# A two-layer hybrid backbone on eight cores: twelve conditioning chunks ahead of the first layer against four, with the scan's set-up split around the first projection

**Profile.** How to read it: one execution, slowest core, us unless ns; L and a number is a source line. 1 busy time by engine, 2 the same in 40 slices (tenths; PEclk the granted TensorE clock), 3 DMA queues, 4 the chain that set the end, 5 groups by cost and what they waited for, 6 DMA issues and landing times.

```text
span 2085.9 us, 25410 instructions; the slowest of 8 cores (2060.4 to 2085.9 us)
## 1 busy us (share of the span) xinstructions
PE 1611.4 (77%) x7766; PEld 723.2 (35%) x7766; DVE 1035.6 (50%) x1876; ACT 906.7 (43%) x1305; POOL 493.8 (24%) x634
## 2 busy tenths in 40 slices
PE   0043668687659899979999976767788899999995
PEld 0043223233323334434444432323332334444442
DVE  2533646376743346575453556456653355332334
ACT  0100327687667834030202135877787923112023
POOL 2243431066541110022222104046541000000000
PEclk9999988899989999989999989989999999999997
DMA  9755164334454260342225255121131052222302
GB/s 187 164 98 101 38 133 76 91 63 85 92 100 88 67 131 11 56 94 52 66 57 98 84 164 78 52 65 46 60 91 52 1 121 40 42 41 48 60 15 121
DMA packets 90724, 163.14 MB, mean 78 GB/s; under 512 B 35952, under 2 KB 55024, under 8 KB 84320
## 3 DMA queue, kind: packets, MB, share of 16 engines
q0 software_dynamic: 37232, 76.11, 22.7%
q1 hardware_dynamic: 53360, 85.40, 12.5%
HBM read 195.55 MB, written 42.01 MB: 114 GB/s over the span
## 4 chain that ended last, share of the span: by engine, by line
PE 54%; DVE 14%; DMA 10%; issue 7%; ACT 7%; SPq 5%; POOL 2%; DVEq 0%; ACTq 0%; POOLq 0%
PE pp L1824 15%; PE pp L1800 14%; PE pp L1395 5%; PE pp L1416 4%; DVE Qr L747 3%; PE pp L1778 3%; PE pp L1154 3%; DMA Xr<-tab_dr 3%; SPq L1726 2%; DMA prm_dr<-Qr 2%; PE pp L1504 2%; DMA ndgv<-Kr 1%; PE pp L927 1%; DVE Hr L637 1%; DMA h_sb<-h 1%
## 5 line engine op out<-in xcount | busy, mean ns | idle before, releaser
L1429 ACT ACTIVATE Xr<-pp 128x1024 bf16<-128x1024 f32 x416 | 413.9, 1024 | 131.3 <-PE pp L1395 127.5
L1800 PE MATMUL pp<-Hr,Vr 128*128 128x512 bf16 x1536 | 342.6, 383 | 5.4 <-DVE Xr L1833 5.4
L1824 PE MATMUL pp<-Kr,Vr 128*128 128x512 bf16 x1536 | 339.7, 383 | 0.0
L1416 PE MATMUL pp<-Xr,Vr 128*128 128x512 bf16 (+1 forms) x896 | 264.4, 377 | 44.5 <-DVE Xr L1538 44.4
L1395 PE MATMUL pp<-Qr,Kr 128*128 128x512 bf16 (+1 forms) x896 | 260.6, 379 | 43.8 <-ACT Xr L1429 29.1
L1810 ACT ACTIVATE Vr<-pp 128x512 bf16<-128x512 f32 x192 | 113.5, 598 | 358.8 <-PE pp L1800 350.8
L1833 DVE SCALAR_TENSOR_TENSOR Xr<-pp,mod_sb,Xr 128x512 f32<-128x512 f32 x192 | 142.4, 750 | 155.2 <-PE pp L1824 154.0
L1800 PEld LDWEIGHTS pp<-Hr,Vr 128*128 128x128 bf16 x1536 | 151.3, 99 | 189.3 <-issue 14.0
L1824 PEld LDWEIGHTS pp<-Kr,Vr 128*128 128x128 bf16 x1536 | 151.2, 99 | 183.5 <-issue 6.3
L1816 DVE TENSOR_TENSOR Kr<-Vr 128x512 bf16<-128x512 bf16 x192 | 81.9, 440 | 197.6 <-ACT Vr L1810 197.0
L1154 PE MATMUL pp<-Hr,Xr 128*128 128x512 bf16 x480 | 128.5, 420 | 28.9 <-DVE Vr L1117 15.1
(11 more groups left out here) (196 smaller groups left out, 2052.3 us busy)
## 6 DMA issues: line engine op xcount, KB each, us to landing
Vr<-w POOLq DMA_DIRECT2D x32, 1024.0 KB, 10.6
Vr<-wada POOLq DMA_DIRECT2D x12, 1024.0 KB, 22.6
Xr<-xT SPq DMA_DIRECT2D x6, 2048.0 KB, 25.8
Ur<-wada POOLq DMA_DIRECT2D x48, 256.0 KB, 4.5
Xr<-prm_dr SPq DMA_DIRECT2D x16, 512.0 KB, 3.7
Xr<-tab_dr SPq DMA_DIRECT2D x16, 384.0 KB, 4.5
xpark<-Xr SPq DMA_DIRECT2D x3, 2048.0 KB, 6.3
Xr<-xpark SPq DMA_DIRECT2D x3, 2048.0 KB, 10.1
```

The source lines that it names most:

```text
L1416: ins = pe.matmul(bank(obank(u, e))[:, qc], lhsT=V4[:, vt, h["v"], 64 * e:64 * e + 128], rhs=pT[i % 3][:, at:at + n], start=(k == 0 and j ...
L1429: act.activation(out=pT[i % 3], in_=PP[i % 2][:, :], func=AF.Exp, scale=UNITS[u][1]["sc"]).then_inc(*a_ex.mark((l, i)))
L1800: ins = pe.matmul(bank(b), lhsT=W1V[n % 4][:, c, m0:m0 + 128], rhs=Ht[:, c, g * 512:(g + 1) * 512], start=(c == 0), stop=(c == 7))
L1824: ins = pe.matmul(bank(b), lhsT=W2V[2 + j // 4][:, j % 4, f * 128:(f + 1) * 128], rhs=aT[:, j, g * 512:(g + 1) * 512], start=(j == 0), sto ...
```

**Starting point.**

| what | us |
|---|---|
| median of three runs (2088.1 to 2097.85) | 2090.46 |
| the profiled execution, its own time | 2086.96 |
| span of its slowest core (core 3) | 2085.9 |
| TensorE busy in that span | 1611.4 (77%) |
| DVE, ScalarE, GpSimd busy | 1035.6, 906.7, 493.8 |

**Computes.**

```python
def adaln(cond, p):
    return jax.nn.silu(cond.astype(F32)) @ p['w_ada'] + p['b_ada']      # 1024 -> 6 x 1024, per layer

def layer(x, mod, p, lam_init, ctx, angs):
    sh1, sc1, g1, sh2, sc2, g2 = jnp.split(mod.astype(x.dtype), N_MOD, axis=-1)
    h = rmsnorm(x, p['norm1_g']) * (1.0 + sc1) + sh1
    mix, st = token_mixers(h, p, lam_init, ctx, angs)    # differential, GQA and latent attention, S5 scan; one output projection
    x = x + g1 * mix
    h = rmsnorm(x, p['norm2_g']) * (1.0 + sc2) + sh2
    x = x + g2 * sq_relu_mlp(h, p)
    return x, st
...
    a_bar = jnp.exp(lam * dt)                            # in ssm_scan: its tables depend on the weights alone
    b_bar = ((a_bar - 1.0) / lam)[..., None] * lax.complex(b_re.astype(F32), b_im.astype(F32))
```

**Modification.** Four of the twelve conditioning chunks (the shift and scale of layer 0's first norm) stay ahead of the layer. The other 32 tiles of layer 0 and the first 16 of layer 1 are done in the attention of layer 0, the last 32 of layer 1 in the attention of layer 1. Two batches of the set-up come before the first projection, the third and fourth between groups of its early part. The input projection takes the tiles of keys first; only what writes queries waits for the clearing. The values' second copy goes from DVE to ScalarE. In the attention the scan's parameters of step gp + 2 are asked for ahead of the stores of step gp. The weight tiles of the input projection are reordered on the host to match.

```diff
-TILES = ("cq6", "cq7", "ckv", "gk", "gq0", "gq1", "dk0", "dk1", "dq0", "dq1")
+TILES = ("dk0", "dk1", "gk", "ckv", "cq6", "cq7", "gq0", "gq1", "dq0", "dq1")
...
-            return max(end_of(("y", x[1] - 2, 1)), end_of(("HT", x[1] - 2, 1)), end_of(("yg", x[1] - 2))) + 6.0
+            return max(end_of(("y", x[1] - 2, 1)), end_of(("HT", x[1] - 2, 1)), end_of(("yg", x[1] - 3)) if x[1] > 2 else 0.0) + 8.0
         if x[0] == "ygT":
-            return end_of(("yg", 7)) + 8.0
+            return end_of(("yg", 7)) + 12.0
         if x[0] == "tile":
-            return end_of(("adai", x[1])) + 5.0
+            return end_of(("adai", x[1])) + 6.0
...
+    ADA = [[(0, n) for n in range(16, 48)] + [(1, n) for n in range(16)], [(1, n) for n in range(16, 48)]]
+
+    def pe_ada_tile(w_tile, ps, first):
...
             for w in sACT.new((pe_in, (l, "v", k, g)), *([(d_vst[k], (l, n - 4))] if g else [])):
                 act.wait_ge(*w)
-            act.copy(vst[k], bank((6 * g + 2 + k) % 4)[:, 0:384]).then_inc(*a_in.mark((l, "v", k, g)))
-
-    def dve_early(l, g):
-        for k in range(4):
-            for w in sDVE.new((a_in, (l, "v", k, g))):
-                dve.wait_ge(*w)
-            kt = 4 + 4 * g + k
-            ps = bank((6 * g + 2 + k) % 4)
-            dve.tensor_copy(V5[:, kt, 0:2, 0:3:2, :], ps[:, 0:256].rearrange("p (r a d) -> p r a d", r=2, a=2))
-            dve.tensor_copy(V5[:, kt, 2:4, 0:3:2, :], ps[:, 256:384].rearrange("p (r d) -> p r d", r=2).unsqueeze(2)
-                            .to_broadcast([128, 2, 2, 64])).then_inc(*v_in.mark((l, "v", k, g)))
+            act.copy(vst[k], ps[:, 0:384]).then_inc(*a_in.mark((l, "vs", k, g)))
+            act.copy(V5[:, kt, 0:2, 0:3:2, :], ps[:, 0:256].rearrange("p (r a d) -> p r a d", r=2, a=2))
+            act.copy(V5[:, kt, 2:4, 0:3:2, :], ps[:, 256:384].rearrange("p (r d) -> p r d", r=2).unsqueeze(2)
+                     .to_broadcast([128, 2, 2, 64])).then_inc(*a_in.mark((l, "v", k, g)))
...
-        for w in sACT.new((v_h, nrm_no("n1", l, 2, 7)), (g_sb, (l, "zero")), *([(d_park, 2)] if l else [])):
+        for w in sACT.new((v_h, nrm_no("n1", l, 2, 7)), *([(d_park, 2)] if l else [])):
...
-                for w in sACT.new(ev_from(l, st, t, g), *(VOUT(l) if st in ("EVK20", "EVK31") else [])):
+                for w in sACT.new(ev_from(l, st, t, g), *(VOUT(l) if st in ("EVK20", "EVK31") else []),
+                                  *([(g_sb, (l, "zero"))] if t in QUERIES else [])):
...
         for n in range(4):
             tile(n)
+        if l == 0:
+            for st in batch(3, "prod") + ["zero"]:
+                pool_build(0, st)
         pool.dma_start(out=ckvp, in_=pckv_d[l]).then_inc(*d_ckvp.mark(l))
...
+    def pool_ada_tile(l, n):
+        tl, t = ADA[l][n]
+        for w in sPOOL.new((pe_ada, ADA[l][n - 2]) if n >= 2 else (d_ud, (l, 1))):
+            pool.wait_ge(*w)
+        pool.dma_start(out=adab[n % 2], in_=wada_d[tl, t]).then_inc(*d_ada[n % 2].mark((l, n)))
...
         params(1)
         for gp in range(8):
+            if gp + 2 < 8:
+                for w in sSP.new((pe_ax, (l, "y", gp, 1)), (v_ax, (l, "HT", gp, 1))):
+                    sp.wait_ge(*w)
+                params(gp + 2)
             for w in sSP.new((g_ax, (l, "yg", gp))):
                 sp.wait_ge(*w)
             i, g0 = gp // 4, (2 * gp) % 8
             for s in range(8):
                 sp.dma_start(out=y_dr[l % 2, i, g0 * 16:g0 * 16 + 32, s, :].rearrange("(g c) k -> c g k", c=16),
                              in_=Ug[16 * s:16 * s + 16, 2 * gp:2 * gp + 2, :]).then_inc(*d_yd.mark((l, gp, s)))
-            if gp + 2 < 8:
-                for w in sSP.new((pe_ax, (l, "y", gp, 1)), (v_ax, (l, "HT", gp, 1))):
-                    sp.wait_ge(*w)
-                params(gp + 2)
...
-    ORDERS = [attention_orders(48), attention_orders(0)]
+    ORDERS = [attention_orders(len(ADA[l])) for l in range(2)]
 
     ADA0 = [wbuf[c].rearrange("p (n c m) -> p n c m", n=4, c=8) for c in range(4)]
 
-    def start_steps(c):
-        return BUILD[3 * c:3 * c + 3]
+    SETUP = BUILD[1:BUILD.index("gin") + 1]
+
+    def batch(j, *names):
+
+        return [st for st in BUILD if isinstance(st, tuple) and st[1] == j and st[0] in names]
...
-        for c in range(12):
-            for w in sPE.new((d_ada[c % 4], (0, c)), *hold[c % 2]):
+        def built(j):
+            for st in batch(j, "tr", "mm"):
+                pe_build(0, st)
+
+        for g in range(2):
+            for c in range(8):
+                pe_sum("n1", 0, g, c)
+            if g == 0:
+                built(0)
+                built(1)
+        for c in range(4):
+            for w in sPE.new((d_ada[c], ("c", c)), *hold[c % 2]):
                 pe.wait_ge(*w)
             for n in range(4):
-                ins = pe_ada_tile(0, n, lambda kc: ADA0[c % 4][:, n, kc, :], bank(c % 2)[:, 2 * n:2 * n + 2], n == 0)
-            ins.then_inc(*pe_ada.mark((0, c)))
-            hold[c % 2] = [(v_ada, (0, c))]
-            for st in start_steps(c):
-                pe_build(0, st)
+                ins = pe_ada_tile(lambda kc: ADA0[c][:, n, kc, :], bank(c % 2)[:, 2 * n:2 * n + 2], n == 0)
+            ins.then_inc(*pe_ada.mark(("c", c)))
+            hold[c % 2] = [(v_ada, ("c", c))]
         for l in range(2):
-            if l == 0:
-                for g in range(2):
-                    for c in range(8):
-                        pe_sum("n1", 0, g, c)
             pe_early(l, 0)
             for c in range(8):
                 pe_sum("n1", l, 2, c)
             pe_early(l, 1)
+            if l == 0:
+                built(2)
             pe_early(l, 2)
+            if l == 0:
+                built(3)
...
+        for st in SETUP:
+            act_build(0, st)
+
+        for w in sACT.new((v_set, "csT"), (v_set, "lam")):
+            act.wait_ge(*w)
+        for g in range(2):
+            for c in range(8):
+                act_sq("n1", 0, g, c)
+            act_r("n1", 0, g)
+            if g == 0:
+                for st in batch(0, "tr") + batch(1, "tr"):
+                    act_build(0, st)
...
-        for c in range(12):
-            for st in start_steps(c):
+        def built(j, *names):
+            for st in batch(j, *names):
                 dve_build(0, st)
-            for w in sDVE.new((pe_ada, (0, c))):
+
+        for st in SETUP:
+            dve_build(0, st)
+        for j in range(2):
+            built(j, "prod")
+            built(j, "mm")
+        for c in range(4):
+            for w in sDVE.new((pe_ada, ("c", c))):
                 dve.wait_ge(*w)
             dve.tensor_tensor(out=mod[:, 0, 4 * c:4 * c + 4, :], in0=bank(c % 2)[:, 0:8].rearrange("p (n k) -> p n k", k=2),
                               in1=cols[:, 0, C_ADA + 4 * c:C_ADA + 4 * c + 4].unsqueeze(2).to_broadcast([128, 4, 2]), op=ADD).then_inc(
-                *v_ada.mark((0, c)))
-        for w in sDVE.new((v_ada, (0, 11))):
+                *v_ada.mark(("c", c)))
+        for w in sDVE.new((v_ada, ("c", 3))):
             dve.wait_ge(*w)
         dve_scale(0, 0)
-        dve_scale(0, 1)
         for l in range(2):
             if l == 0:
                 dve_h("n1", 0, 0)
                 dve_h("n1", 0, 1)
-            dve_early(l, 0)
+                built(2, "prod")
             dve_h("n1", l, 2)
-            dve_early(l, 1)
-            dve_early(l, 2)
+            if l == 0:
+                built(2, "mm")
+                built(3, "prod")
+                built(3, "mm")
             dve_inproj(l)
...
+            for w in sDVE.new((v_ada, ADA[l][-1])):
+                dve.wait_ge(*w)
+            dve_scale(l, 1)
+            if l == 0:
+                dve_scale(1, 0)
...
     def gpsimd_program():
         pool.dma_start(out=mats[:, :, :], in_=mats_d).then_inc(*d_ccast.mark(0))
 
-        def ada(c):
-            if c >= 4:
-                for w in sPOOL.new((pe_ada, (0, c - 4))):
-                    pool.wait_ge(*w)
-            pool.dma_start(out=ADA0[c % 4], in_=wada_d[0, 4 * c:4 * c + 4].rearrange("n p c m -> p n c m")).then_inc(*d_ada[c % 4].mark((0, c)))
-
         for c in range(4):
-            ada(c)
+            pool.dma_start(out=ADA0[c], in_=wada_d[0, 4 * c:4 * c + 4].rearrange("n p c m -> p n c m")).then_inc(*d_ada[c].mark(("c", c)))
         pool.memset(Kr[:, 0:12288].bitcast(F32), 0.0).then_inc(*g_set.mark("k"))
-        for c in range(12):
-            for st in start_steps(c):
-                pool_build(0, st)
-            if c + 4 < 12:
-                ada(c + 4)
-            if c == 4:
-                pool_small(0)
+        pool_small(0)
+        for st in SETUP + batch(0, "prod") + batch(1, "prod") + batch(2, "prod"):
+            pool_build(0, st)
         for l in range(2):
             if l == 0:
                 for w in sPOOL.new((g_set, "k")):
                     pool.wait_ge(*w)
             pool_inproj(l)
-            if l == 0:
-                for w in sPOOL.new((d_ud, (0, 1))):
```

(108 more changed lines are left out.)

5 lines of the change are left out of this document (1 added, 4 removed).

**Predicted.** The prediction took a serial chain, four set-up batches ahead of the first projection, and not an engine, to bound the kernel there. Its terms 55 - 5 + 15 - 6 gave 59 us, so 2090 - 59 = 2031 us, range 2008 to 2060.

**Effect.** The kernel now needs 2.6% less time.

The changed kernel takes 2035.66 us (median of four runs, 2032.86 to 2039.44), against 2090.46 us before. The ratio is 0.974, with a 95% interval from 0.9714 to 0.9765.

The account below looks back on a forecast made before the run.

Parts of the forecast that it names:

- The front: Ahead of layer 0's input projection: early projection some 80 us sooner, input projection near 232 us instead of 287.4, 55 us gained.
- The store between two batches: In the scan's table set-up: 8 us instead of 17.7 with eight adaptive chunks fewer on the queues, an estimate.
- The charge of 5 us for the clearing and the loads behind it: Clearing of the query region and loads queued behind it move into the early projection of layer 0, costing 5 us.
- The 15 us for the earlier requests of the scan's parameters: In the attentions: parameters requested before the y stores; 17.9 us wait in layer 0, 15 us back over both layers.
- The 6 us for 32 more conditioning tiles in layer 1: Layer 1 takes on 32 tiles at 0.34 us each, 11 us of TensorE, of which 6 us are charged.
- The sum: Whole kernel: 55 - 5 + 15 - 6 = 59 us gained, so 2090 - 59 = 2031 us.
- The way to a slower kernel: Late batches keep 34 us stride, clearing delays weight tiles, layer 1's 32 tiles each stall TensorE: about 2105 us; slower 0.03.

**Why the prediction was right in its sum, and where its steps missed.**

The kernel became faster for two reasons, and a loss ate into both. The first is the serial set-up of the scan's tables: before, four batches over one set of buffers ran one behind the other ahead of the first projection, with eight more conditioning chunks loading beside them; now two do. It gives 55.5 us at the start of the input projection of layer 0. With all four batches put ahead again that start moved from 225.4 to 264.9 us, so 39.5 of the 55.5 us are the batches; in total that kernel was only 19.7 us slower, as its input projection had no wait for weight tiles and was 16.6 us shorter. The second is the attention. With the requests of the scan's parameters behind the stores again and the old constants of the instruction order, the two attentions took 24.3 and 19.0 us more, and the time went from 0.974 to 0.9941 of that before, some 42 us. Of all parts undone alone this one counts most. The loss is the new order of the weight tiles, 31.1 us.

The forecast was 2031 us and the time 2035.66. The mechanisms that it named were there, but two of its terms were far too small, with opposite signs: it had 5 us of loss in the input projections where 30 were lost, and 9 us net in the attentions where 27 were gained. That the total came within 5 us is luck.

- The front. The forecast had the early projection some 80 us sooner and the input projection 55 us sooner (near 232 us, by the core that it read). Measured: 75.7 and 55.5 us; the two late batches between the groups were to give 25 us back and gave 20. The first batch was put at 82 us and came at 81.0. The forecast had the two batches and the normalisation end near 150 us, which would have made the gain 88 us and not 80; the projection started at 160.1.
- The store between two batches. It was put at 8 us instead of 17.7, beside 15 us of other work, and its median went from 16.4 to 4.4 us. That bought less than the forecast took it to: with all four batches ahead and no store on the chain of waits, a batch still took 28.5 us instead of 34, because eleven of DVE's products, 7.88 us that had run inside the wait for the store, then stood on the chain and took 11.35 us beside GpSimd's. Of the 75.7 us at the early projection, 58.5 go to the two batches and 17.2 are what is left with all four still ahead.
- The charge of 5 us for the clearing and the loads behind it. This is the step that failed. The input projection of layer 0 grew by 22.6 us, from 113.9 to 136.5, and that of layer 1 by 7.5. Requesting two weight tiles ahead of the 16 small loads took 14.6 us off layer 0, which is the whole wait for weight tiles in the trace. Putting the old tile order back took 23.4 us off layer 0 and 8.0 off layer 1, 31.1 in total. So either of the two takes that wait away: it needs the late request and the new order of the tiles, and the forecast priced the order at nothing. With the tiles of keys first TensorE comes to the fifth tile at 262 us, before GpSimd, busy with the clearing, the 16 small loads and other small ones, requests it at 267.8; with the old order it needs that tile at 282.8.
- What is left of that loss, some 8 us in each layer, is the order itself. Where it goes was only in part seen: in layer 1 TensorE waits 3.9 us ahead of one matmul (L1181) for a copy by DVE (L1320), a wait that is absent with the old order. In layer 0 a part is no wait at all: TensorE's busy time in the stage was 85.5 us for 337 recorded matmuls before (granted clock 0.87), 89.7 for 332 after (0.82), and 85.7 for 342 with the old order (0.87).
- The 15 us for the earlier requests of the scan's parameters. The mechanism was right and the size wrong. The forecast looked only at the 17.9 us that TensorE waited for the tables in layer 0; in layer 1 of the same trace it waited 10.7 us more for them. With the requests moved but the old constants the attentions were 11.7 and 9.1 us shorter than with both undone; the other 12.6 and 9.9 us came with the order of the attention, which was worked out anew with changed constants and which the forecast did not price.
- The 6 us for 32 more conditioning tiles in layer 1. Leaving them out took 13.9 us off that attention and 17.4 off the total. The TensorE row of 0.34 us for a tile (11 us for 32) was a lower bound and not an upper one.
- The sum. 55.5 at the input projection, less 22.6, plus 25.3 in the first attention, less 7.5 in the second input projection, plus 1.6 in the second attention, and 2.4 elsewhere, is 54.7 us; the forecast had 59.
- The way to a slower kernel. It named the clearing that holds up the later weight tiles, and that did happen, for 14.6 us. Its other two parts did not: the late batches came 24 us apart and not 34 (their first transposes start at 191.7 and 215.8 us), and the tiles in layer 1 cost 14 us and not a stall each.

One part of the change was not undone alone: the values' second copy on ScalarE instead of DVE. The stage that holds it in layer 1, the early projection, lost 1.3 us.

The best kernel measured here is the changed one with the tile order of before, 2004.58 us: the new order gave away 31.1 us, more than half of the 54.8 us that the whole change gained.

**What to carry to other kernels.**

A change of several parts can be right in its sum while parts cancel: take the start of each stage on all cores, before and after, and look for a stage that became longer. When an engine that issues loads is given other work, compare the time of each of its later requests with the time at which the consumer will get there, since making the consumer's early work lighter brings that point forward. Where an instruction order is worked out by a model, a new constant in it is a change of its own and has to be priced.

**What the runs showed of the hardware.**

One DVE instruction was held until the end of a GpSimd one. Before the change the clearing of the query region fell on the first normalised chunk (timeline of core 3, one row for GpSimd and four for DVE):

```profile
219.35 10.34 POOL L974 MEMSET Qr<- 128x12288 f32 x1 [6.83 <-DMA prm_dr<-Qr]
...
220.82 1.41 DVE L631 SCALAR_TENSOR_TENSOR Nr<-Xr,mod_sb,Nr 128x512 f32<-128x512 f32 x2 [5.53 <-ACT Nr L621]
222.15 7.83 DVE L637 TENSOR_SCALAR Hr<-Nr,mod_sb 128x512 bf16<-128x512 f32 x1
230.08 0.75 DVE L631 SCALAR_TENSOR_TENSOR Nr<-Xr,mod_sb,Nr 128x512 f32<-128x512 f32 x1
230.75 0.50 DVE L637 TENSOR_SCALAR Hr<-Nr,mod_sb 128x512 bf16<-128x512 f32 x1
```

The tensor_scalar ends at 229.98 us, 0.3 us after the memset at 229.69, and takes 7.83 us where its neighbour takes 0.50. The two scalar_tensor_tensor of the same 128x512, begun inside the same memset, took 1.41 us together, no longer than the later one of 0.75. The Trainium skill, "SBUF — State Buffer", section "Who interferes with whom", states that DVE in a two-port mode, which tensor_scalar can enter, and GpSimd take the shared ports as a lock for a whole instruction. The trace agrees. The held instruction lay on the chain of waits before the change. With all four batches ahead again the clearing fell on the same place and a tensor_scalar took 5.75 us, and that kernel still began its early projection 17.2 us sooner than the one before; so at most the 2.1 us between 7.83 and 5.75 are in those 17.2. What the collision costs alone was not measured.

The granted clock of TensorE differed by stretch. From 161 to 229 us after the change, where groups of the projection alternate with the small matmuls of the batches, it was 0.76, and most bf16 matmuls of 512 columns took 0.63 us instead of 0.38; in the same projection without batches between its groups it was 0.87 (before the change, 238 to 287 us). In the attention of layer 0 it was 0.91 before, 0.95 after, 0.91 with the requests behind the stores again, and 0.93 with the requests ahead but the old order. So it was higher where the waits were fewer; what that gave in time was not measured alone, and after allowing for the matmul records missing from the trace it is a few us of TensorE's busy time.
